# One HBM array for all weight places, with partitions outermost

**Profile.** The page is one execution under the profiler, slowest core; times in us unless marked ns, Lnnn a source line. Parts: engine busy times, 40 slices in busy tenths (PEclk is TensorE's granted clock), DMA queues, the critical chain, the costliest instruction groups (busy, mean ns, idle before and its releaser), DMA issues.

```text
span 965.8 us, 7600 instructions; the slowest of 8 cores (959.9 to 965.8 us)
## 1 busy us (share of the span) xinstructions
PE 659.4 (68%) x3220; PEld 258.0 (27%) x3220; DVE 284.3 (29%) x391; ACT 108.3 (11%) x194; POOL 60.2 (6%) x63
## 2 busy tenths in 40 slices
PE   3465579778988999899889798875655533223326
PEld 0031133223433334343333263321222200000004
DVE  1002041344344316341441120000103374443342
ACT  0110020001110001001022232000112110000001
POOL 2000000000000000000000000000001222222210
PEclk9987588998987788788889998565577755565557
DMA  9999999999999999999999999999999999999994
GB/s 271 335 336 339 339 341 342 344 341 340 338 343 342 344 342 325 336 340 337 337 339 339 340 339 338 343 340 346 341 335 341 334 346 337 344 346 346 345 337 178
DMA packets 22940, 322.78 MB, mean 334 GB/s; under 512 B 2549, under 2 KB 2678, under 8 KB 2810
## 3 DMA queue, kind: packets, MB, share of 16 engines
q1 hardware_dynamic: 17002, 242.61, 74.2%
q0 software_dynamic: 5904, 79.69, 23.9%
HBM read 322.03 MB, written 0.26 MB: 334 GB/s over the span
## 4 chain that ended last, share of the span: by engine, by line
DMA 67%; PE 27%; DVE 4%; issue 1%; ACT 1%; SPq 0%; DVEq 0%
DMA ring<-w_ada_dram 18%; DMA ring<-w_units_dram 16%; DMA ring<-uv_dram,eidx 16%; PE ps L702 12%; DMA ring<-w_out_dram 6%; PE ps L716 5%; DMA ring<-w_gb_dram 5%; DMA ring<-w_query_dram 4%; DMA ring<-w_brb_dram 3%; PE ps L1067 2%; DVE acc L1116 2%; PE ps L764 1%; DVE ring L1441 1%; DMA facts<-facts_dram 1%; PE ps L1009 1%; PE ps L732 1%
## 5 line engine op out<-in xcount | busy, mean ns | idle before, releaser
L702 PE MATMUL ps<-ring,hT 128*128 128x512 f32 x576 | 304.2, 688 | 44.5 <-DMA ring<-w_units_dram 42.7
L702 PEld LDWEIGHTS ps<-ring,hT 128*128 128x128 f32 x576 | 122.4, 219 | 229.5 <-issue 163.3
L1116 DVE SCALAR_TENSOR_TENSOR acc<-ring,cs,acc 128x2048 f32<-128x2048 f32 x45 | 105.8, 2351 | 128.8 <-DMA ring<-w_ada_dram 125.7
L1067 PE MATMUL ps<-ring,fa 128*32 128x512 f32 x208 | 46.8, 1037 | 87.8 <-DVE fa L1432 87.8
L1441 DVE CUSTOM_DVE_ANT_0 ring<-ring,h2rep 128x2048 f32<-128x2048 f32 x26 | 59.5, 2292 | 86.8 <-DMA ring<-uv_dram,eidx 86.7
L764 PE MATMUL ps<-ring,csb 128*32 128x512 f32 x256 | 50.6, 936 | 46.3 <-DMA ring<-w_ada_dram 46.0
L716 PE MATMUL ps<-ring,hT 128*32 128x512 f32 x448 | 67.4, 694 | 11.4 <-DMA ring<-w_gb_dram 11.4
L444 POOL DMA_INDIRECT ring<-uv_dram,eidx x26 | 41.4, 1592 | 102.1 <-PE ps L1067 77.9
L1067 PEld LDWEIGHTS ps<-ring,fa 128*32 128x32 f32 x208 | 8.3, 162 | 124.2 <-DVE fa L1432 103.2
L732 PEld LDWEIGHTS ps<-consts,ps_sb 128*128 128x128 f32 x224 | 33.2, 225 | 29.9 <-issue 29.8
L716 PE MATMUL ps<-ring,yT 128*32 128x512 f32 x128 | 27.4, 1004 | 19.0 <-DMA ring<-w_out_dram 19.0
(11 more groups left out here) (275 smaller groups left out, 390.2 us busy)
## 6 DMA issues: line engine op xcount, KB each, us to landing
ring<-w_ada_dram SPq DMA_DIRECT2D x40, 2048.0 KB, 23.1
ring<-w_units_dram SPq DMA_DIRECT2D x40, 2048.0 KB, 23.3
ring<-w_gb_dram SPq DMA_DIRECT2D x8, 2048.0 KB, 24.8
ring<-w_out_dram SPq DMA_DIRECT2D x8, 2048.0 KB, 29.8
ring<-w_query_dram SPq DMA_DIRECT2D x6, 2048.0 KB, 28.3
ring<-w_half_dram SPq DMA_DIRECT2D x4, 2048.0 KB, 20.6
ring<-w_bra_dram SPq DMA_DIRECT2D x4, 2048.0 KB, 28.4
ring<-w_brb_dram SPq DMA_DIRECT2D x4, 2048.0 KB, 27.5
```

Of the source, the lines that this page charges most:

```text
L702: mm = pe.matmul(ps[t][:, :], hT[:, 4 * j + k, P * t:P * t + P], ring[:, c % RING, k, :], start=(j == 0 and k == 0), stop=(j == 3 and k == 3))
L1067: mm = pe.matmul(ps[2][OWN * g:OWN * g + OWN, :], fa[:, (pair // GROUP) % 2, pair % GROUP, :], rows_of(pair, 1)[:, W * g:W * g + W], start ...
L1116: ins = dve.scalar_tensor_tensor(d, w, cs[:, k:k + 1], d, ALU.mult, ALU.add)
```

**Old kernel.**

| | before |
|---|---|
| time, median of 3 (us) | 967.81 (965.76 to 968.34) |
| profiled execution, time (us) | 967.57 |
| profiled execution, span of the slowest core (us) | 965.8 |
| spans of the eight cores (us) | 959.9 to 965.8 |
| PE busy (us) | 659.4 (68%) |
| DVE busy (us) | 284.3 (29%) |
| HBM read (MB) | 322.03 |
| mean rate over the span (GB/s) | 334 |

**Computes.**

```
ada = silu(c) @ w_ada + b_ada            # shift1, scale1, gate1, shift2, scale2, gate2
h   = rmsnorm(x) * (1 + scale1) + shift1
parts = h @ w_in                         # q|k|v, HGRN2 q|f_fwd|f_bwd|i|g, gate_A, gate_B
y   = sigmoid(gate_A) * (diff_attention(...) @ W_A) + sigmoid(gate_B) * (hgrn2(...) @ W_B)
x  += gate1 * (y @ w_out)
h2  = rmsnorm(x) * (1 + scale2) + shift2
x  += gate2 * peer(h2)                   # 128 experts per token, rows of peer_u and peer_v
out = rmsnorm(x)
```

**Change tried.** A function lists the 117 loads in the order in which the kernel issues them. The host stacks their places into one array, partition first: `stream[p, n]` holds the 16 KB that load n brings to partition p. Load n reads `stream[:, n]`, so its 128 runs lie 117 x 16 KB apart, and the run of a partition begins where that of load n - 1 ended. What is loaded, into which chunks, in which order and with which waits stays the same. The later gate places, which other transfers read, stay in their own array, as does the table of the experts.

```diff
+def place_order():
+
+    at = [0]
+
+    def modulation(n):
+        for _ in range(n):
+            s, k = divmod(at[0], KT)
+            at[0] += PER
+            yield ("w_half", k // PER) if s == GATE2 else ("w_ada", s, k // PER)
+
+    yield from modulation(2 * KT // PER)
+    for u, (_, _, tiles) in enumerate(ALL):
+        for j in range(4):
+            yield "w_units", u, j
+            if j < 3 or u % 2:
+                yield from modulation(tiles - 1)
+    for name, parts in (("w_gb", 4), ("w_bra", 2), ("w_brb", 2), ("w_out", 4), ("w_query", 4)):
+        for n in range(4):
+            for j in range(parts // PER):
+                yield name, n, j
+    for b in range(EARLY):
+        yield "w_gate", b
...
-        def stream(user, src):
-
-            loads.append(src)
+        def stream(user, *key):
+
+            assert order[len(loads)] == key
+            loads.append(a["stream"][:, len(loads)])
...
-                all_part, own_part = stream("pe_used", a["w_units"][u, j])
+                all_part, own_part = stream("pe_used", "w_units", u, j)
...
+    streams = {}
+    for flip, unit in units.items():
+        at = {**places, "w_units": unit}
+        parts = [at[name][tuple(key)] for name, *key in place_order()]
+        streams[flip] = np.stack(parts, 1)
...
-            "w_units": units[flipped],
+            "stream": streams[flipped],
```

More of the change, by code:

```diff
@@ L281, in stream @@
             return [len(chunks) - PER + n for n in range(PER)]
+        order = list(place_order())
         ada_at, all_at, own_at, gate_at = {}, [], {}, []
@@ L289, in stream_ada @@
                 s, k = divmod(next_ada[0], KT)
-                src = a["w_half"][k // PER] if s == GATE2 else a["w_ada"][s, k // PER]
-                for m, c in enumerate(stream("pe_used" if s < GATE1 else "ada_used", src)):
+                key = ("w_half", k // PER) if s == GATE2 else ("w_ada", s, k // PER)
+                for m, c in enumerate(stream("pe_used" if s < GATE1 else "ada_used", *key)):
                     ada_at[s, k + m] = c
@@ L295, in stream_own @@
         def stream_own(i, name, n, parts=4):
-            own_at[i] = [c for j in range(parts // PER) for c in stream("pe_used", a[name][n, j])]
+            own_at[i] = [c for j in range(parts // PER) for c in stream("pe_used", name, n, j)]
         stream_ada(2 * KT)
@@ L319, in layer @@
         for b in range(EARLY):
-            gate_at += stream("pe_used", a["w_gate"][b])
+            gate_at += stream("pe_used", "w_gate", b)
         by_sync = own_at[WQ + 3][0] // PER
@@ L1509 @@
     w_last = x["w_ada"][0].reshape(KT, P, 6, NG, W)[:, :, 5]
-    shared = {
+    places = {
         "w_ada": whole(w_ada[:, :, :, by_use[:5]].transpose(3, 0, 2, 1, 4, 5)),
@@ L1515 @@
                   .reshape(KT // 2 // PER, P, PER, 4, W),
+        **w,
+    }
+    streams = {}
[3 more added lines that the diff above has]
+        streams[flip] = np.stack(parts, 1)
+    shared = {
+        "w_gate": places["w_gate"],
         "lrow": np.concatenate([x["diff_lq1"][0], x["diff_lk1"][0], x["diff_lq2"][0], x["diff_lk2"][0]]).reshape(1, 4 * DK),
@@ L1519 @@
         "uv": np.concatenate([x["peer_u"][0], x["peer_v"][0]], 1),
-        **w,
     }
```

**Forecast.** The prediction took HBM reads to bound the kernel throughout: 245 MB of weights at 340 GB/s take 722 of 967.8 us, and 2 us of a possible 9 us gain gave 966 us, range 956 to 977 us.

**Effect.** The kernel needs nearly the same time, 0.39% less.

| | before | after |
|---|---|---|
| time, median (us) | 967.93 (28 runs) | 964.07 (27 runs) |
| ratio, 95% interval | | 0.9961 (0.9950 to 0.9971) |
| profiled execution, time (us) | 967.57 | 963.59 |
| span of the slowest core (us) | 965.8 | 961.9 |
| spans of the eight cores (us) | 959.9 to 965.8 | 957.8 to 961.9 |

The kernel became faster by 0.39%, 3.9 us. Every ratio in this document is taken from fast runs alone, without those in which part of the chip ran in a slower state, and is not the quotient of the two medians, from which it differs by up to 0.002. Bytes, packets and issues are as before; only the rate differs. The page after, slowest core 7: DMA busy tenths, totals and the chain by engine and by line.

What follows compares the result with a forecast made beforehand.

Steps and rivals of the forecast that it cites:

- That the reads bound the kernel: Whole kernel: bound by HBM reads from start to end, DMA nine tenths busy in 39 of 40 slices, 322.78 MB.
- The sum, 2 us: Weight stream: 245 MB take 722 us at 340 GB/s, 713 at the gather's 344; of 9 us less, 2 taken.
- The place of a 16 KB run in HBM hardly matters; the engines' own rate seems to set it: Weight stream against gather: contiguous reads at 340 and 338 GB/s, random 16 KB rows at 344 and 345, engines as full.
- The strongest way to a slower kernel, a fixed stride that makes the engines or two cores collide in the memory: Weight stream: at core 7's 334 GB/s, 245 MB take 735 us, kernel 981; slower by over 0.3% had chance 0.26.

**Why the prediction was right in its range, and where it was wrong.**

The prediction said 966 us, no measurable change, with a range of 956 to 977 us. The kernel took 964.07 us, 0.9961 (0.9950 to 0.9971) of before. The time is in the range, but the change is a small real gain, nearly twice the 2 us that the prediction put in its sum. It lies in the 0.34 given to faster by over 0.3%, not in the 0.40 given to within 0.3%. So the forecast of no measurable change missed, and that the time lies near 966 us does not bear out its reasons: the rate of the weights moved by under 1%.

**The cause.** The gain comes from how the 128 runs of one transfer lie to each other in HBM: before, they lay end to end in 2 MB. Laid end to end again inside the one array, in the order of use, the weights gave nothing (the kernel took 1.0008 of the time before); spread again but with the places shuffled, so that no partition's run continued its last one, the kernel took 0.9944. A mere 4 KiB of unused space behind each 16 KB run, with each transfer still in one compact region, gave 0.9969, and 16 KiB of it 0.9974. Neither the continuation that the change is named for nor the one array brings the gain. By these ratios either gap brought most of the gain, 0.31% and 0.26% against the 0.39% of the change. The one wide step that ran beside the gap of 4 KiB on one chip, 120 x 16 KB, was 2.1 us faster still (959.83 and 961.96 us); whether distance brings that was not shown. Why end-to-end runs are slower, whether by the part of the memory that they meet in or by how a contiguous transfer is shared out among the 16 engines, was not shown either.

**That the reads bound the kernel: right.** A stream faster by 0.7% (340.5 to 342.9 GB/s, mean of eight cores, 100 to 700 us) shortened the kernel with nothing else touched, and with the runs 2 MiB apart, an edit of the weights' layout alone, it took 1.6658 of the time.

**The sum, 2 us: too small.** The prediction allowed 0 to 9 us from a rate between 340 and 344 GB/s and took 2, as it gave the gather's higher rate mostly to its queue. Its two rates were those of one core; by the mean of the eight cores the gather had 342.8 GB/s and the weights 340.5, and the change brought the weights to 342.9, the whole of that edge. The last weight packet of SyncE's queue landed 7 us earlier (734 to 727 us after the first, mean of eight cores), of which the mean span kept 4.0 us (963.8 to 959.8) and the time 3.9. The rest was given back behind the weights: the last gathered row landed 5.7 us earlier. In the gather stretch, 770 to 930 us, the eight cores' mean rate was 342.8 GB/s before and 341.8 after; why was not tried.

**"The place of a 16 KB run in HBM hardly matters; the engines' own rate seems to set it": wrong.** This step read a DMA share of 1.00 at 340 GB/s as engines at their own limit. With the runs 2 MiB apart instead of 117 x 16 KB, the share was still 0.97 to 0.99 in the weight stretches, at 174 to 206 GB/s, and the kernel took 1.6658 of the time. So a share near 1.00 does not show engines at their own limit; that the packets wait for the memory is the likely reading, as only the step changed, but no run shows where the time goes. The packets of the kernel before left room as well: the fastest tenth of the 16 KB packets took 611 ns and the mean one 771; an estimate from 611 ns is 16 x 16,384 B / 611 ns = 429 GB/s, a quarter above what was moved. Of these 160 ns the change took off 8; what holds the others was not tried. The gather's random rows, at 344 to 345 GB/s on the slowest core, showed that one kind of spread does no harm, and, read the other way, that end to end is a little slower.

**The strongest way to a slower kernel, a fixed stride that makes the engines or two cores collide in the memory: a stride can do it, but not this one.** Steps of 117 and of 120 x 16 KB gain (0.9961 and 0.9952), one of 128 x 16 KB is a collapse. That a collision is behind it is inferred; who meets whom was not shown. The prediction's price for it, 981 us from a stretch with 334 GB/s, was far off: with the collapse the kernel took 1,612.73 us. The Trainium skill, page "DMA: Bandwidth & Descriptors", section "Latency and other measured facts", lists 164 GB/s per direction for copies with 16 KiB runs 2 MiB apart; this trace agrees in kind, with 174 to 206 GB/s for loads. The same row advises to pad the pitch by a few KiB or to lay tiles out contiguously; here both avoid the collapse, and the contiguous layout is the slower of the two by 0.3%, as 0.9969 with 4 KiB of padding shows.

**What to carry to other kernels.**

A DMA share near 1.00 says that packets are under way, not that the engines set the rate: here it stood at 0.97 with 174 GB/s. Compare the rate with that of another stage of the same kernel, as the mean of all cores: the gather's 342.8 against the weights' 340.5 GB/s was the better sign here, as the change brought the weights to 342.9. Packets that differ much (611 ns for the fastest tenth, 771 on average) are no price for it, as the layout took off only 8 ns. Runs of a transfer that are neither end to end nor 2 MiB apart gave 0.3 to 0.6% here for nothing but a host-side layout. When places are put in one array with partitions outermost, work out the step between partitions first: 117 or 120 places of 16 KB were fine, 128 cost 67%; steps of 512 KiB or 1 MiB were not tried.

**What the runs showed of the hardware that was not expected.**

- A step of 2 MiB between the 128 runs of a transfer halved the rate: 174 to 206 GB/s in the weight stretches of core 7, with packets of 1,387 ns on average, while the gather in the same kernel ran at 342 GB/s.
- A step of 15 x 128 KiB did no harm (0.9952 of the time before), nor did one of 32 KiB in a compact region (0.9974): neither a factor of 128 KiB in the step nor a small power of two is enough for the collapse.
- Fully contiguous transfers of 2 MB were slightly slower than the same runs with 4 KiB between them (with the gaps the kernel took 0.9969 of the time before, interval 0.9956 to 0.9983).
